# Strassen's seven products for the second MLP matrix in blocks 1 to 3, and convolution taps by DMA

## What was changed

In blocks 1 to 3 `w2`, the hidden values and the output are each cut into 2 x 2 quarters (channels by channels, channels by tokens), and the product is formed from Strassen's seven products of quarters: 28 groups of 16 matmuls of 256 columns. Block 0 stays as it was, but in another order of output channels. The five weight sums that Strassen needs are formed by VectorE, 20 pieces of 128 x 2048, during block 0's `down` and block 1's `up`, stored to DRAM, and then streamed back for each block into eight buffers that lie in the quarters of `w2` no longer needed. The sums of hidden quarters are formed by VectorE in each block: one beside `up`, four at the start of the products. Each product is added from PSUM to one or two quarters of the residual. The residual is read during `up`, block 3's normed input is kept in DRAM meanwhile, and its last row sums are still done in two halves of tokens. The tap matrices come from a DRAM input by a transfer for each head in place of GpSimd's four instructions.

```diff
+DORD = (0, 4, 1, 5, 2, 6, 3, 7)
+W2L = (0, 1, 4, 5, 2, 6, 3, 7)
+PRODS = ("bottom", "top", "diag", "a22", "right", "a11", "left")
+STREAMED = ("bottom", "top", "diag", "right", "left")
 W1B = (0, 1, 4, 5)
...
+    x2a = [at("x2a%d" % b, [128, 4, 512], F32, off_h + (24, 24, 8, 8)[b] * KB) for b in range(4)]
     x2b = at("x2b", [128, 4, 512], F32, R2 + 96 * KB)
+    part = [at("part%d" % i, [128, 16, 128], BF16, R2 + 32 * KB + (8 * (i // 2) + (4 if i % 2 == 0 else 32)) * KB)
+            for i in range(8)]
+    hx = at("hx", [128, 16, 256], BF16, off_h)
+    hy = [None] + [at("hy%d" % b, [128, 16, 256], BF16, off_h + 8 * b * KB) for b in range(1, 4)]
+    wsum = [at("wsum%d" % i, [128, 16, 128], BF16, off_h + 4 * i * KB) for i in range(2)]
...
+    def group(b, m, j):
+        return 8 + 28 * (b - 1) + 4 * m + j
+    def piece_at(b, m, j):
+        return 20 * (b - 1) + 4 * STREAMED.index(PRODS[m]) + j
+    def x2_done(b, j):
+        if b == 0:
+            return DORD.index(j) + 1
+        return group(b, 5, j) + 1 if j < 4 else group(b, 6, j - 4) + 1
+    def x2_half_done(j):
+        return group(3, 4, j) + 1 if j < 4 else group(3, 3, j - 4) + 1
...
@@ sp_prog
+        def keep_sum(i):
+            j, c = i // 5, i % 5
+            e.wait_ge(v_ws, i + 1)
+            e.dma_start(out=ws_d[4 * c + j], in_=wsum[i % 2][:]).then_inc(d_ws[i % 2], 16)
...
+        e.dma_start(out=h3_d, in_=hT[:, 3, :, :]).then_inc(d_h3s, 16)
+        load_high(0)
+        e.wait_ge(d_h3s, 32)
+        load_low(0)
+        for i in range(14):
+            keep_sum(i)
+        write_out(0)
+        for i in range(14, 17):
+            keep_sum(i)
+        for i in range(4):
+            e.wait_ge(d_out[i], 16)
+        load_low(1)
+        load_high(1)
+        for i in range(17, 20):
+            keep_sum(i)
+        write_out(1)
+        for i in range(4):
+            e.wait_ge(d_out[i], 32)
+        e.wait_ge(pe_2, group(1, 5, 3) + 1)
+        load_low(2)
+        load_high(2)
+        e.dma_start(out=hT[:, 3, :, :], in_=h3_d).then_inc(d_h3r, 16)
+        write_out(2)
+        for i in range(4):
+            e.wait_ge(d_out[i], 48)
+        load_low(3)
+        load_high(3)
...
@@ pe_prog: conv, up, products
-                e.wait_ge(p_dg, 4 * (h + 1))
+                e.wait_ge(d_dg, 16 * (h + 1))
...
+        def product(b, m, j):
+            kind = PRODS[m]
+            i = group(b, m, j)
+            e.wait_ge(v_2, i - 2)
+            if j == 0:
+                if kind == "bottom":
+                    e.wait_ge(v_1, 32 * b + 16)
+                elif kind == "top":
+                    e.wait_ge(v_1, 32 * b + 32)
+                elif kind == "diag":
+                    e.wait_ge(v_hx, 4 * b)
+                else:
+                    e.wait_ge(v_hd, 4 * (b - 1) + {"a11": 1, "left": 2, "right": 3, "a22": 4}[kind])
+            if kind == "a11":
+                w = w2[:, j, 0:16, :]
+            elif kind == "a22":
+                w = w2[:, 4 + j, 16:32, :]
+            else:
+                n = piece_at(b, m, j)
+                e.wait_ge(d_part[n % 8], 16 * (n // 8 + 2))
+                w = part[n % 8][:]
+            r = {"bottom": hid[:, 0:16, 0:256], "top": hid[:, 16:32, 256:512], "diag": hx[:], "a22": hid[:, 16:32, 0:256],
+                 "right": hid[:, 16:32, 256:512], "a11": hy[b][:], "left": hid[:, 0:16, 256:512]}[kind]
+            for f in range(16):
+                ins = e.matmul(banks[W2B[i % 3]][:, 0:256], lhsT=w[:, f, :], rhs=r[:, f, :], start=f == 0, stop=f == 15)
             ins.then_inc(pe_2, 1)
...
+                for m in range(7):
+                    for j in range(4):
+                        product(b, m, j)
+                        if b == 3 and m == 5 and j == 1:
+                            sum3(3)
...
@@ vec_prog
+        def add_product(b, m, j):
+            kind = PRODS[m]
+            i = group(b, m, j)
+            t0, t1 = slice(0, 256), slice(256, 512)
+            up_left = (x2a[b], j, t0, False)
+            up_right = (x2a[b], j, t1, False)
+            low_left = (x2b, 4 + j, t0, False)
+            low_right = (x2b, 4 + j, t1, False)
+            uses = {"diag": (up_left, low_right), "top": (up_left[:3] + (True,), up_right),
+                    "bottom": (low_left, low_right[:3] + (True,)), "a22": (up_left, low_left), "right": (up_left,),
+                    "a11": (up_right, low_right), "left": (low_right,)}[kind]
+            e.wait_ge(pe_2, i + 1)
+            if m == 0 and j == 0:
+                e.wait_ge(d_x1r[0], 16 * (b + 1))
+                e.wait_ge(d_x1r[1], 16 * (b + 1))
+            elif m > 0:
+                e.wait_ge(v_2, i - 3)
+            for xx, jj, cs, minus in uses:
+                gate = hv[:, NGT2 + jj:NGT2 + jj + 1] if minus else modL[:, 40 + jj:41 + jj]
+                ins = e.scalar_tensor_tensor(out=xx[:, jj % 4, cs], in0=banks[W2B[i % 3]][:, 0:256], scalar=gate,
+                                             in1=xx[:, jj % 4, cs], op0=ALU.mult, op1=ALU.add)
+            ins.then_inc(v_2, 1)
+        def weight_sum(i):
+            j, c = i // 5, i % 5
+            a11, a12 = w2[:, j, 0:16, :], w2[:, j, 16:32, :]
+            a21, a22 = w2[:, 4 + j, 0:16, :], w2[:, 4 + j, 16:32, :]
+            if c == 0:
+                e.wait_ge(d_w2[j], 16)
+                e.wait_ge(d_w2[4 + j], 16)
+            if i == 0:
+                e.wait_ge(pe_1, 32)
+            if i >= 2:
+                e.wait_ge(d_ws[i % 2], 16 * (i // 2 + 1))
+            p, q, op = {"bottom": (a21, a22, ALU.add), "top": (a11, a12, ALU.add), "diag": (a11, a22, ALU.add),
+                        "right": (a12, a22, ALU.subtract), "left": (a21, a11, ALU.subtract)}[STREAMED[c]]
+            e.tensor_tensor(out=wsum[i % 2][:], in0=p, in1=q, op=op).then_inc(v_ws, 1)
+        def hidden_diag(b, q):
+            if q == 0 and b == 1:
+                e.wait_ge(d_ws[0], 176)
+                e.wait_ge(d_ws[1], 176)
+            elif q == 0:
+                e.wait_ge(pe_2, group(b - 1, 2, 3) + 1)
+            e.wait_ge(v_1, 32 * b + 16 + 4 * (q + 1))
+            e.tensor_tensor(out=hx[:, 4 * q:4 * q + 4, :], in0=hid[:, 4 * q:4 * q + 4, 0:256],
+                            in1=hid[:, 16 + 4 * q:20 + 4 * q, 256:512], op=ALU.add).then_inc(v_hx, 1)
+        def hidden_rest(b, n):
+            q11, q12 = hid[:, 0:16, 0:256], hid[:, 0:16, 256:512]
+            q21, q22 = hid[:, 16:32, 0:256], hid[:, 16:32, 256:512]
+            if n == 0:
+                e.wait_ge(pe_1, 32 * (b + 1))
+                e.wait_ge(v_1, 32 * (b + 1))
+                e.tensor_tensor(out=hy[b][:], in0=q12, in1=q22, op=ALU.subtract).then_inc(v_hd, 1)
+            elif n == 1:
+                e.tensor_tensor(out=q12, in0=q11, in1=q12, op=ALU.add).then_inc(v_hd, 1)
+            elif n == 2:
+                e.wait_ge(pe_2, group(b, 1, 3) + 1)
+                e.tensor_tensor(out=q22, in0=q21, in1=q22, op=ALU.add).then_inc(v_hd, 1)
+            else:
+                e.tensor_tensor(out=q21, in0=q21, in1=q11, op=ALU.subtract).then_inc(v_hd, 1)
...
+                if b == 1 and 7 <= f < 19 and f % 2 == 1:
+                    weight_sum(14 + (f - 7) // 2)
+                if b > 0 and f >= 19 and f % 4 == 3:
+                    hidden_diag(b, f // 4 - 4)
+            if b == 0:
+                for i in range(8):
+                    residual2(i)
+                    if i > 0:
+                        weight_sum(2 * i - 2)
+                        weight_sum(2 * i - 1)
+            else:
+                hidden_rest(b, 0)
+                for m in range(7):
+                    for j in range(4):
+                        add_product(b, m, j)
+                        if m == 0 and j == 1:
+                            hidden_rest(b, 1)
+                        if m == 1 and j == 3:
+                            hidden_rest(b, 2)
+                        if m == 2 and j == 0:
+                            hidden_rest(b, 3)
+                        if b < 3:
+                            if m == 5 and j >= 2:
+                                add3(b, j - 1)
+                            if m == 6:
+                                add3(b, 3 + j)
+                        else:
+                            if m == 4 and j == 1:
+                                add3(3, 1)
+                            if m == 4 and j >= 2 or m == 5 and j == 0:
+                                n = 2 * (j - 1) if m == 4 else 6
+                                add3(3, n)
+                                add3(3, n + 1)
+                            if m == 5 and j >= 2:
+                                add3(4, j - 1)
+                            if m == 5 and j == 3:
+                                final(3, (0, 1))
+                            if m == 6:
+                                add3(4, 3 + j)
+                            if m == 6 and j < 3:
+                                final(3, (2 * j + 2, 2 * j + 3))
```

(149 more changed lines are left out.)

2 lines of the change are left out of this document (removed).

## What the kernel has to compute

```python
def sq_relu_mlp(h, w1, w2):                  # h: tokens x 1024, w1: 1024 x 4096, w2: 4096 x 1024
    return jnp.square(jax.nn.relu(h @ w1)) @ w2

def depthwise_conv(u, w, b):                 # w: 4 taps x 1024 channels
    ...
    for k in range(CONV_WIDTH):
        y = y + up[:, k:k + t] * w[k]
    return y
...
    xc_l = depthwise_conv(ux_l, conv_w[i], conv_b[i])
    ...
    x = x + gt1 * branch_merge(...)
    x = x + gt2 * sq_relu_mlp(modulate(rms_norm(x, g_mlp[i]), sh2, sc2), w1[i], w2[i])
    return rms_norm(x, g_final)
```

## Baseline

| | before |
|---|---|
| time, median of 3 (lowest, highest) | 1064.63 us (1064.29, 1064.67) |
| the profiled execution: own time | 1064.39 us |
| the profiled execution: span on the slowest core | 1062.8 us |
| spans of the eight cores | 1055.6 to 1062.8 us |
| PE / DVE / ACT / POOL busy, share of the span | 92% / 52% / 47% / 15% |
| chain that ended last: PE / DVE / issue / DMA / POOL | 79% / 7% / 6% / 5% / 1% |
| 1000 to 1045 us, 256-column matmuls: PE busy, DVE busy, granted clock | 45.00 us, 12.87 us, 1.00 |
| 1053 to 1062.8 us, the end: PE busy, DVE busy | 0.99 us, 4.16 us |
| DMA in a later MLP block (873 to 928 us): busy share, rate | 0.11, 39 GB/s |
| PE's wait at L545 for the load of `wmb_s` | 2.8 us, once |
| the longest waits of PE after 560 us: L645 for DVE; L592 for DVE (2 times) | 1.9 us; 1.7 us |

### Profiler output for the unedited kernel

The page is one execution under the profiler, slowest core; times in us unless marked ns, Lnnn a source line. Parts: engine busy times, 40 slices in busy tenths (PEclk is TensorE's granted clock), DMA queues, the critical chain, the costliest instruction groups (busy, mean ns, idle before and its releaser), DMA issues.

```text
span 1062.8 us, 14724 instructions; the slowest of 8 cores (1055.6 to 1062.8 us)
## 1 busy us (share of the span) xinstructions
PE 973.6 (92%) x4983; PEld 469.9 (44%) x5070; DVE 550.3 (52%) x754; ACT 496.5 (47%) x679; POOL 161.6 (15%) x166
## 2 busy tenths in 40 slices
PE   2588798999999889998999999999999999999996
PEld 0233433444444434443444444444444444444685
DVE  5588765777887787635467742124212421223224
ACT  3375464988898898712534453003310331023211
POOL 4001110533552300105160010000000000000000
PEclk9589999999999999999999999999999999999998
DMA  9973003344435212692426989902020102002202
GB/s 228 186 215 80 4 13 54 61 72 73 73 61 94 46 30 46 95 235 89 164 99 116 203 175 162 211 5 80 1 80 1 70 10 80 1 2 78 80 2 80
DMA packets 23098, 91.75 MB, mean 86 GB/s; under 512 B 2545, under 2 KB 7282, under 8 KB 15986
## 3 DMA queue, kind: packets, MB, share of 16 engines
q0 software_dynamic: 12960, 45.09, 26.3%
q1 hardware_dynamic: 10066, 45.71, 12.3%
HBM read 119.11 MB, written 16.78 MB: 128 GB/s over the span
## 4 chain that ended last, share of the span: by engine, by line
PE 79%; DVE 7%; issue 6%; DMA 5%; ACT 2%; POOL 1%; DVEq 0%; SPq 0%; ACTq 0%; POOLq 0%
PE bank L634 21%; PE bank L617 21%; PE bank L534 5%; PE bank L592 4%; PE bank L562 4%; PE bank L515 4%; PE bank L579 3%; PE bank L430 3%; DMA wma<-wma 3%; PE bank L411 3%; PE bank L500 3%; PE bank L442 2%; PE bank L523 2%; DMA xb<-x 1%; DVE tm L1239 1%
## 5 line engine op out<-in xcount | busy, mean ns | idle before, releaser
L634 PE MATMUL bank<-hid,w_s 128*128 128x512 bf16 (+1 forms) x1265 | 221.7, 336 | 0.8
L617 PE MATMUL bank<-hT,w_s 128*128 128x512 bf16 x1003 | 221.0, 379 | 1.1
L634 PEld LDWEIGHTS bank<-hid,w_s 128*128 128x128 bf16 x1280 | 125.2, 98 | 96.7
L617 PEld LDWEIGHTS bank<-hT,w_s 128*128 128x128 bf16 x1024 | 100.2, 98 | 122.2 <-issue 2.3
L915 ACT ACTIVATE hid<-bank 128x512 bf16<-128x512 f32 x128 | 76.3, 596 | 133.3 <-PE bank L617 133.2
L1276 DVE TENSOR_TENSOR hid<-hid 128x512 bf16<-128x512 bf16 x128 | 53.6, 425 | 141.4 <-ACT hid L915 141.3
L1496 POOL TENSOR_SCALAR dg<-identf_s,vecs 128x128 bf16<-128x128 f32 x32 | 72.2, 2266 | 40.1 <-PE bank L442 32.5
L515 PE MATMUL bank<-hT,wg_s 128*128 128x512 bf16 x249 | 60.8, 387 | 5.3 <-ACT g2b L865 3.9
L592 PE MATMUL bank<-mg,wout_s 128*128 128x512 bf16 x251 | 58.0, 386 | 5.7 <-DVE xp L1251 4.3
L562 PE MATMUL bank<-hT,wg_s 128*128 128x512 bf16 x250 | 55.7, 379 | 2.3 <-ACT g L881 2.1
L430 PE MATMUL bank<-hT,wx 128*128 128x512 bf16 x250 | 57.4, 379 | 0.3
(11 more groups left out here) (165 smaller groups left out, 1247.1 us busy)
## 6 DMA issues: line engine op xcount, KB each, us to landing
w_s<-w POOLq DMA_DIRECT2D x16, 1024.0 KB, 28.8
xb<-x SPq DMA_DIRECT2D x8, 1024.0 KB, 11.8
wmb_s<-wmb POOLq DMA_DIRECT2D x16, 512.0 KB, 6.4
xp<-x SPq DMA_DIRECT2D x8, 1024.0 KB, 9.7
x_scr<-xp SPq DMA_DIRECT2D x8, 1024.0 KB, 9.6
wma<-wma POOLq DMA_DIRECT2D x4, 1024.0 KB, 20.3
x2a<-x_scr SPq DMA_DIRECT2D x4, 1024.0 KB, 6.7
x2b<-x_scr SPq DMA_DIRECT2D x4, 1024.0 KB, 9.2
```

The source lines that it names most:

```text
L617: ins = e.matmul(banks[W1B[i % 4]][:], lhsT=w1[:, ff, k, :], rhs=hT[:, b, k, :], start=k == 0, stop=k == 7)
L634: ins = e.matmul(banks[W2B[i % 3]][:, 0:cs.stop - cs.start], lhsT=w2[:, j, f, :], rhs=hid[:, f, cs], start=f == 0, stop=f == 31)
```

## Forecast, written ahead of the run

TensorE was taken to set the time where the change acts. From 1064.6 us, less 19.0 for Strassen's products and 2.0 for the taps, plus 2.5 for VectorE's delays, came 1046.1 us; predicted 1046 us, 1040 to 1056.

## Timing with the edit

The kernel now needs 1.3% less time.

The changed kernel takes 1050.80 us (median of 4, 1048.33 to 1053.61) where the kernel before took 1064.65 us (median of 4, 1064.29 to 1066.34): a ratio of 0.9865, 95% interval 0.9848 to 0.9883, or 13.9 us less by the medians. A later set of the two on another occasion gave 0.9844 (0.9823 to 0.9865). The comparisons leave out executions in which one die ran at a lower clock.

The account below looks back on a forecast made before the run.

Parts of the forecast that it names:

- The main cause: Second MLP matrix, blocks 1 to 3: Strassen's 448 matmuls of 256 columns take 49.2 us a block, saving 19.0 us together.
- The price of a matmul: Strassen's products, blocks 1 to 3: 109.8 ns per 256-column matmul, taken from block 3 of the kernel before.
- VectorE's bunch of sums: Start of each Strassen block: VectorE's bunched additions delay TensorE 0.5 to 1 us a block, 2.5 us in all.
- The estimate of 2.3 us for 4096 bf16 elements: VectorE's sums of hidden values: 2.3 us each, four of them, 9.2 us a block.
- 37 us of VectorE work: Strassen blocks: VectorE's additions, hidden sums and row-sum additions, some 37 us, fit beside 49 us of products.
- Block 3: the step that failed: Block 3's second MLP matrix: Strassen's products at 49.2 us in place of 56.2 us, saving 7.0 us.
- the tail: After the last product: this stretch stays as it is, with no change in time counted.
- The taps: Tap matrices by DMA: GpSimd's 8.7 us leave the chain ahead of a weight load that held TensorE 2.8 us; gain 2 us.
- The way to a slower kernel: Blocks with 4.4 us hidden sums and a late piece: TensorE loses 7 to 8 us each, about 1067 us; slower 0.05.

## Afterwards

### Why the prediction was right, and where its terms were off

The forecast was 1046 us, 1040 to 1056; measured were 1050.8 us, and about 1048.4 in a later set of the same two kernels. The main cause is the one it named: Strassen's products are 448 matmuls of 256 columns a block, as many columns as 224 of the 512-column matmuls where there were 256. TensorE is busy there for all but 0.5 us, and from its first matmul to the end the MLP falls from some 456.4 to some 441.4 us on every core. An eighth product put back, its result unused, cost 6.8 us a block and made the kernel slower than before (1073.5 us).

- **The price of a matmul.** 109.8 ns was taken from the 256-column products that block 3 already had; without the sums of hidden quarters a block's products took 48.90 us, 109.2 ns each. The Trainium skill, "TensorE: Matmul & The Clock Gate", section "Back-to-back issue gap", gives N / 2.4 + 2.5 ns as the gap of an isolated matmul, by estimate 109.2 ns at 256 columns, and a shorter spacing for a stream with weight loads at 512 columns, 131 ns. Such streams ran here at 109.2 ns and, at 512 columns, at 216 to 217 ns (256 in 55.26 and 55.47 us): the measurement agrees with the first figure and not with the second, and it decides.
- **VectorE's bunch of sums.** In Strassen's scheme VectorE forms four sums of 4096 hidden values at the start of a block's products, and 0.5 to 1 us of delay a block was allowed for them; leaving them out gave 1.13 us a block. The estimate of 2.3 us for 4096 bf16 elements was right (2.29), and so was the forecast that 37 us of VectorE work beside the products mostly fits: 33.2 us in a stretch of 50. Blocks 1 and 2 saved 5.4 and 5.2 us.
- **Block 3: the step that failed.** Its saving was put at 7 us less the same allowance, no wait was counted for the row sum in the midst of its products, and the tail was to stay as it is. Core 4 saved 4.1 us from the block's start to the end: of the 7.0 us, 1.1 went to the bunch of sums, 1.45 to a new wait at the first row sum, and 0.35 to the second, where TensorE waited 2.25 us in place of 1.90. The timeline ahead of the first shows ScalarE squaring into one buffer and VectorE adding it, each waiting for the other, with an addition every 1.1 us. The program asks for two additions a group of 16 matmuls there, 2.2 us beside the group's 1.75:

```profile
1021.15 0.42 ACT L1018 ACTIVATE sq<-x2a 128x256 f32<-128x256 f32 x1 [0.69 <-DVE acc L1379]
1021.74 0.43 DVE L1379 TENSOR_TENSOR acc<-acc,sq 128x256 f32<-128x256 f32 x1 [0.29 <-ACT sq L1018]
1022.26 0.42 ACT L1018 ACTIVATE sq<-x2b 128x256 f32<-128x256 f32 x1 [0.69 <-DVE acc L1379]
1022.85 0.42 DVE L1379 TENSOR_TENSOR acc<-acc,sq 128x256 f32<-128x256 f32 x1 [0.68 <-ACT sq L1018]
...
1025.08 0.43 DVE L1379 TENSOR_TENSOR acc<-acc,sq 128x256 f32<-128x256 f32 x1 [0.68 <-ACT sq L1018]
...
1025.65 0.67 PE L730 MATMUL bank<-acc,ones 128*128 128x256 f32 x2 [1.45 <-DVE acc L1379]
```

  Most of the results came earlier than this bunch. Four of the half's eight were complete with the `a22` product (VectorE's last addition to them began at 1014.30 us), the other four with the `right` product behind it (the last at 1020.98). The program's order held the squares back: the first was taken at 1016.28 us, and VectorE's last two additions of squares stand behind its addition of the first result of `a11`, the product that follows `right`. The run with an eighth product, put between `right` and `a11`, shows what that order costs. TensorE had 7.0 us more to do there, yet VectorE stood idle until the first result of `a11` came, and 0.89 of the 1.45 us stayed:

```profile
1048.37 0.48 DVE L1418 SCALAR_TENSOR_TENSOR x2a<-bank,modL,x2a 128x256 f32<-128x256 f32 x1 [6.34 <-PE bank L720]
...
1050.83 0.67 PE L730 MATMUL bank<-acc,ones 128*128 128x256 f32 x2 [0.89 <-DVE acc L1385]
```

  No run moved the squares forward, so what an earlier place would give back is not shown. At the second row sum VectorE adds the square before the last ahead of the last square; this is read from the timeline alone.
- **The taps.** The mechanism was right and the size too small: 2 us were counted for tap matrices that come by DMA and not from GpSimd; these alone gave a ratio of 0.9963 (0.9945 to 0.9981), 3.9 us. The forecast counted the wait for a weight load behind GpSimd's work (2.78 us, 1.34 after). It left out that the granted clock fell behind the wait, to 0.78 and 0.80 in two stretches of 4 us, and that eight matmuls there took 3.29 us in place of 1.89. The two make 2.8 us on core 4; the rest is not traced.
- **What the sum had no term for.** The time is that of the slowest of eight cores, and cores come to the MLP at different times, by chance from execution to execution: 597.8 to 605.3 us in the changed kernel's profile, 599.1 to 606.6 before, up to 611.2 on a core of the kernel with Strassen alone. On that core a VectorE addition took 4.05 us and ended just behind GpSimd's stream of additions, TensorE waited 2.25 us, and its granted clock was 0.60 behind the wait. Such additions came in the kernel before too. So the same changed kernel took 1047 to 1049.4 us in six executions and 1053 in two, and the MLP's 15.0 us and the taps' gain together became 13.9 us in the first set and about 16 in the later one. That the sum came out as near as it did is in part luck: the MLP gave 15.0 us where 16.5 were forecast (19.0 less 2.5), the taps alone 3.9 where 2 were, and these two errors offset each other. What held up the two executions of 1053 us is not known, as they left no trace.
- **The way to a slower kernel.** The forecast saw it in hidden sums of 4.4 us each and in streamed weight pieces that land late. It did not come about: a sum took 2.29 us, and TensorE waited for no piece.

What stays open: with Strassen the quickest cores need 119.0 us from the first output projection to the MLP, without it 118.3, though that code was not changed. Of these 0.7 us, TensorE's waits for VectorE's tile `mg` show 0.4 (1.3 us in place of 0.9). No run was made for it.

### What to carry to other kernels

Where TensorE runs end to end, fewer matmul columns are worth most of their price (here 5.2 and 5.4 us a block where 6.4 and 6.6 were possible: 55.26 and 55.47 less 48.90), and that price is read from a stretch of the same kernel that has the new form; an extra piece of dummy work tells quickly whether the engine is the path. Elementwise work that comes with it is not judged by its sum beside TensorE's time, but by its bunches and by the place of each instruction in its engine's order: an engine that is waited for may have stood idle shortly before, behind an instruction that needed something later. A short wait of TensorE can cost more than its length: here the eight matmuls behind a wait of 2.78 us took 1.40 us longer, at a lower granted clock. Count both.

### What was not expected of the hardware

Some VectorE additions with two SBUF inputs seem to be held up until GpSimd's stream of additions beside them is over: they took 3.8 to 6.1 us in place of 0.68, in 21 cases on 19 of 64 cores, each ending 0.55 us behind that stream. The others beside it took 0.7 to 1.9 us, and no run took GpSimd's additions out, so the cause is inferred. TENSOR_TENSOR and SCALAR_TENSOR_TENSOR came out alike when both inputs lay in SBUF, while SCALAR_TENSOR_TENSOR with one input in PSUM took 0.75 us in the midst of that stream. The Trainium skill, "GPSIMD Engine Reference", section "1. Specifications", says that GpSimd's SBUF interfaces are shared with VectorE, with contention for VectorE instructions in a two-port mode or with two SBUF inputs. These rows agree.
